# Walking the tokens ahead of a core's own in five wider tiles instead of seven, with single buffers

**Profile.** The page is one execution under the profiler, slowest core; times in us unless marked ns, Lnnn a source line. Parts: engine busy times, 40 slices in busy tenths (PEclk is TensorE's granted clock), DMA queues, the critical chain, the costliest instruction groups (busy, mean ns, idle before and its releaser), DMA issues.

```text
span 805.6 us, 16270 instructions; the slowest of 8 cores (797.4 to 805.6 us)
## 1 busy us (share of the span) xinstructions
PE 731.9 (91%) x5449; PEld 676.3 (84%) x5449; DVE 557.4 (69%) x1137; ACT 401.2 (50%) x623; POOL 221.1 (27%) x221
## 2 busy tenths in 40 slices
PE   3896798989898998999999999989999899999992
PEld 1455787979797997989989898979999899999992
DVE  2556876878786568878667776398888886665433
ACT  2237637464655547373484452445554754545430
POOL 0024645162525235224251667531000000000000
PEclk9997899999999999989999999979999999999997
DMA  7963141413131240525211233636543565446512
GB/s 199 335 209 106 54 125 34 148 64 105 54 70 37 74 139 9 150 53 164 100 56 51 76 135 105 211 105 189 177 159 105 209 215 205 151 135 180 180 38 52
DMA packets 23168, 99.98 MB, mean 124 GB/s; under 512 B 1968, under 2 KB 11440, under 8 KB 13744
## 3 DMA queue, kind: packets, MB, share of 16 engines
q1 hardware_dynamic: 23088, 98.95, 38.7%
HBM read 97.89 MB, written 1.06 MB: 123 GB/s over the span
## 4 chain that ended last, share of the span: by engine, by line
PE 71%; DVE 12%; issue 9%; ACT 5%; DMA 1%; DVEq 1%; POOL 0%; ACTq 0%; SPq 0%; POOLq 0%
PE banks L1487 51%; PE bank L1487 3%; PE banks L1648 2%; PE banks L1622 2%; PE bank L1536 2%; PE banks L1574 2%; DVE acc L1036 2%; DMA ada_raw<-ada_first 1%; ACT L645 1%; DVE dt_p L924 1%; PE banks L1747 1%; PE banks L1683 1%; DVE w_lo L1022 1%; PE banks L1706 1%; PE banks L1593 1%
## 5 line engine op out<-in xcount | busy, mean ns | idle before, releaser
L1487 PE MATMUL banks<-h_hi,wx_hi 128*128 128x260 f32 (+1 forms) x640 | 196.3, 307 | 6.4 <-DVE wx_lo L1022 6.4
L1487 PE MATMUL banks<-h_lo,wx_hi 128*128 128x260 f32 (+1 forms) x640 | 186.4, 291 | 0.0
L1487 PE MATMUL banks<-h_hi,wx_lo 128*128 128x260 f32 (+1 forms) x640 | 186.4, 291 | 0.0
L1036 DVE SCALAR_TENSOR_TENSOR acc<-banks,vecs_sb,acc 128x256 f32<-128x256 f32 (+1 forms) x246 | 117.3, 477 | 68.1 <-ACT acc L622 59.3
L1487 PE MATMUL banks<-h_hi,w_hi 128*128 128x258 f32 (+1 forms) x512 | 150.6, 294 | 2.8 <-DVE acc L1456 1.9
L1487 PE MATMUL banks<-h_hi,w_lo 128*128 128x258 f32 (+1 forms) x512 | 145.8, 285 | 0.0
L1487 PE MATMUL banks<-h_lo,w_hi 128*128 128x258 f32 (+1 forms) x512 | 145.8, 285 | 0.0
L1487 PEld LDWEIGHTS banks<-h_hi,wx_hi 128*128 128x128 f32 x640 | 126.1, 197 | 10.1 <-issue 9.5
L1487 PEld LDWEIGHTS banks<-h_lo,wx_hi 128*128 128x128 f32 x640 | 126.3, 197 | 2.3 <-issue 2.2
L1487 PEld LDWEIGHTS banks<-h_hi,wx_lo 128*128 128x128 f32 x640 | 126.0, 197 | 0.0
L558 ACT ACTIVATE w_hi<-raw 128x2048 fp32r<-128x2048 f32 (+1 forms) x59 | 104.0, 1763 | 32.3 <-PE banks L1487 21.8
(11 more groups left out here) (318 smaller groups left out, 1513.8 us busy)
## 6 DMA issues: line engine op xcount, KB each, us to landing
raw<-units SPq DMA_DIRECT2D x64, 1024.0 KB, 5.6
raw<-units SPq DMA_DIRECT2D x16, 704.0 KB, 4.0
ada_raw<-ada_first SPq DMA_DIRECT2D x8, 1024.0 KB, 21.0
x_raw<-x_pre SPq DMA_DIRECT2D x7, 1040.0 KB, 9.8
x_raw<-x_own SPq DMA_DIRECT2D x1, 1048.0 KB, 6.9
x<-x_own SPq DMA_DIRECT2D x1, 1032.0 KB, 12.9
out<-x SPq DMA_DIRECT2D x4, 258.0 KB, 5.8
wsT<-ws_t SPq DMA_DIRECT2D x1, 512.0 KB, 4.7
```

The lines of the kernel that those rows point to most:

```text
L1036: ins = V.scalar_tensor_tensor(out=a[:, 0:t], in0=bank[q % 3][:, lo:lo + t], scalar=vec("cw", 12 * (2 - back) + j), in1=a[:, 0:t], op0=ALU ...
L1487: ins = T.matmul(out, w, a, start=first and n == 0, stop=last and n == 2)
```

**Old kernel.**

- median of 3 (lowest to highest): 804.4 us (803.47 to 805.71)
- profiled execution, span of the slowest core: 805.6 us
- TensorE (PE) busy: 731.9 us, 91%
- VectorE (DVE) busy: 557.4 us, 69%
- ScalarE (ACT) busy: 401.2 us, 50%
- GpSimd (POOL) busy: 221.1 us, 27%
- share of PE in the chain that ended last: 71%
- mean granted TensorE clock of the core: 0.966
- first prefix tile begins / second begins / own tile begins: about 62 / 110 / 372 us

**Reference program.**

```python
h = rmsnorm(x, norm1_g[l]) * (1 + sc1) + sh1
proj = h @ w_in
xbc = jax.nn.silu(causal_dwconv(xbc, conv_w, conv_b))        # width 4, causal
xs, bm, cm = jnp.split(xbc, ...)
dt = jax.nn.softplus(dt_raw + dt_bias)
a_cs = jnp.cumsum(dt * a)                                     # within chunks of 128
states = jnp.einsum("bclgn,bclgrp->bcgrpn", bc, xc * decay_st[..., None])
# scan over chunks: h = h * chunk_decay + states
```

**Patch.** The 1792 prefix tokens are walked as one tile of 256 and four of 384 tokens (260 and 388 columns). In the wide tiles the low part of h is written over x, in place; x rotates through three buffers. The token-major buffers `btok` and `xdec`, double before, are single, so the two state sums of a tile come at other points. Squares are made in pairs of rows and added up by GpSimd in another order, the statistics matmul uses a transpose slot, the decays of a tile come from two matmuls instead of five (a small VectorE sum goes ahead), the dt product follows the tile's first projection. The rotating column buffers `acc` and `xT` have three slots instead of four. The four later modulation vectors are summed and transposed one per wide tile. In the own tile x is projected before C.

```diff
-PW, OW = PT + HALO, OT + HALO
-R = NCORES - 1
+OW = OT + HALO
+TOK = (2 * P,) + 4 * (3 * P,)
+R = len(TOK)
+BACK = [sum(TOK[:r + 1]) for r in range(R)]
+PW0, PW = TOK[0] + HALO, TOK[1] + HALO
...
-ADA_BESIDE = (0, 1, 2, 3, 2, 1, 3, 4)
-ADA_WHEN = {0: (8, 9), 1: (5, 7, 8, 9), 4: (9, 9), 6: (2, 3, 4, 5, 6, 7, 8, 9)}
-DECAY_AT = [5] + [4] * (R - 1)
+ADA_UNITS_BESIDE = 2 * N_ADA // LATE_MODS
+DECAY_AT = 5
+DT_FIRST = [2] + [5] * R
+HIGH_H_AT = [5] + [4] * (R - 1)
...
-        xdec = at_("xdec", [P, 2, 2, GROUP_D], F32, xd_at)
+        xdec = at_("xdec", [P, 3, GROUP_D], F32, xd_at)
-        btok = at_("btok", [P, 2, 2, 2 * P], F32, btok_at)
+        btok = at_("btok", [P, 3, 2 * P], F32, ob_at)
...
+        x_raw = [at_(f"x_raw{n}", [P, KD, PW], F32, a) for n, a in enumerate(x_at)]
+        h_lo = [at_(f"h_lo{n}", [P, KD, PW], F32R, a) for n, a in enumerate(x_at)]
...
             for r in range(1, R + 1):
                 norm_h(r)
+                split_h(r)
                 if r < R:
                     reduce(r + 1)
-                split_h(r)
...
-            def squares_x(r):
-                act.wait_ge(x_in[r % 2], 16 * (r // 2 + 1))
-                act.wait_ge(stat_mm, r)
-                A.activation(x_sq[:, :, 0:width(r)], x_raw[r % 2][:, :, 0:width(r)], ACT.Square).then_inc(sq_ok, 1)
+            def squares_x(r, pairs):
+                for pair in pairs:
...
+                    A.activation((sq_b if pair else sq_a)[:, :, 0:width(r)], x_of(r)[:, 2 * pair:2 * pair + 2, 0:width(r)],
+                                 ACT.Square).then_inc(sq_ok, 1)
...
+            def later_sums(r):
+                dve.wait_ge(da_ok, r + 1)
+                for c in range(chunks(r) - 2, -1, -1):
+                    link(V.tensor_tensor(later[:, c, :], later[:, c + 1, :], da[:, c + 1, :], ALU.add))
+                dve.sem_inc(later_ok, 1)
...
             def decay(r):
-                pe.wait_ge(da_ok, r + 1)
-                T.matmul(b_sum[:, 4, :], strict[:], da[:, 1, :], start=True, stop=False)
-                T.matmul(b_sum[:, 4, :], ones[:], later[:], start=False, stop=True)
-                T.matmul(b_sum[:, 3, :], strict[:], da[:, 0, :], start=True, stop=False)
-                T.matmul(b_sum[:, 3, :], ones[:], da[:, 1, :], start=False, stop=False)
-                T.matmul(b_sum[:, 3, :], ones[:], later[:], start=False, stop=True).then_inc(dec_mm, 1)
+                pe.wait_ge(later_ok, r + 1)
+                n = chunks(r)
+                T.matmul(b_sum[:, 3:3 + n, :], strict[:], da[:, 0:n, :], start=True, stop=False)
+                T.matmul(b_sum[:, 3:3 + n, :], ones[:], later[:, 0:n, :], start=False, stop=True).then_inc(dec_mm, 1)
...
-                for c in range(2):
-                    ins = T.matmul(pair[:, g, :], btok[:, r % 2, c, g * P:(g + 1) * P], xdec[:, g, c, :],
-                                   start=r == 0 and c == 0, stop=r == R - 1 and c == 1)
+                for c in range(chunks(r)):
+                    ins = T.matmul(pair[:, g, :], btok[:, c, g * P:(g + 1) * P], xdec[:, c, :],
+                                   start=r == 0 and c == 0, stop=r == R - 1 and c == chunks(r) - 1)
...
                 if i == 0:
-                    pe.wait_ge(h_ready, 2 * (r + 1))
-                    dt_product(r)
+                    pe.wait_ge(*h_done(r))
                 project(q)
                 if i == 0:
+                    dt_product(r)
+                if i == 1 and r:
                     transpose_dt(r)
+                if i == 3 and r:
+                    add_state(r - 1, 1)
+                if i == 9 and r < R:
+                    add_state(r, 0)
...
+                if 0 < r < R and q == stat_after(r + 1):
+                    stat(r + 1)
+                if i == 8 and 0 < r < R:
+                    mod_columns(r - 1)
```

More of the change, by code:

```diff
@@ L32 @@
 HALO = 4
-PW, OW = PT + HALO, OT + HALO
-R = NCORES - 1
+OW = OT + HALO
+TOK = (2 * P,) + 4 * (3 * P,)
+R = len(TOK)
+BACK = [sum(TOK[:r + 1]) for r in range(R)]
+assert BACK[-1] == PT * (NCORES - 1)
+PW0, PW = TOK[0] + HALO, TOK[1] + HALO
+CHUNK_NO = [sum(TOK[:r]) // P for r in range(R + 1)]
+EDGE = [None] + [next(o for o in (P, 2 * P) if (BACK[r] - o) % PT == 0) for r in range(1, R)]
+M_HALO, M_EDGE = CHUNK_NO[R], CHUNK_NO[R] + R + 1
+N_MASK = M_EDGE + R
 U = 2048
@@ L53 @@
 MOD_ORDER = (0, 1, 3, 4, 2, 5)
[L57 removed]
+LATE_MODS = 4
+SQ_PAIRS = KD // 2
 XN_PARTS = 4
@@ L76 @@
 ADA_UNIT = [n for n, k in enumerate(UNITS) if k == "ada"]
+FIRST_STREAM = W_UNIT[N_RES]
+RAW_SLOT = [(0, 1, 2, 0, 1)[n] if n < N_RES else (n - N_RES) % 2 if n < FIRST_STREAM else (n - FIRST_STREAM) % RAW
+            for n in range(len(UNITS))]
+RAW_NO = [RAW_SLOT[:n + 1].count(RAW_SLOT[n]) for n in range(len(UNITS))]
+RAW_BEFORE = [max((o for o in range(n) if RAW_SLOT[o] == RAW_SLOT[n]), default=None) for n in range(len(UNITS))]
 PER = 10
@@ L89, in conv_tile, with stat_after @@
         return r, "B", i
-    if r == R:
-        return (r, "C", i - 2) if i < 4 else (r, "x", i - 4)
+    if r == R and i >= 4:
+        return (r, "C", i - 4) if i < 6 else (r, "x", i - 4)
     return r, "x", i - 2
+def stat_after(r):
+    return (r - 1) * PER + 1
 TR = []
@@ L99 @@
         TR.append(("c", _q))
+    TR += [("st", r) for r in range(2, R + 1) if stat_after(r) == _q + 3]
 TR += [("v", h) for h in range(GH)] + [("y", k) for k in range(KD)] + [("s", h) for h in range(GH)]
@@ new lines, in build_program @@
+        state, vtok2 = at_("state", [P, D], F32, ob_at), at_("vtok2", [P, D], F32, ob_at + 4 * D)
+        seg_rhs2, cbm2, att2 = new("seg_rhs2", [P, NH, SHORT]), new("cbm2", [P, 2, SHORT]), new("att2", [P, NH, SHORT])
+        X8, OWN8 = 4 * KD * PW, 4 * KD * OW
+        even_at = area(3 * X8)
+        odd_at = area(2 * OWN8 + 4 * U)
+        assert 2 * OWN8 + 4 * U >= 2 * X8 and 16 * U + 16 * OT <= 3 * X8
+        x_at = (even_at, even_at + X8, odd_at)
+        x_raw = [at_(f"x_raw{n}", [P, KD, PW], F32, a) for n, a in enumerate(x_at)]
@@ L266, in build_program @@
         bank[7] = misc[:, :]
-        b_stat = [bank[6 if r < 2 else 7][:, 0:OW] for r in range(R + 1)]
         b_dt = bank[7][:, 264:360].rearrange("p (c h) -> p c h", h=2 * NH)
-        b_sum = bank[7][:, 360:472].rearrange("p (c h) -> p c h", h=NH)
-        b_mod = bank[7][:, 472:488]
+        b_sum = bank[7][:, 388:500].rearrange("p (c h) -> p c h", h=NH)
+        b_mod = bank[7][:, 500:508]
         b_row = [bank[3 + c][0:1, 0:2 * P] for c in range(2)]
@@ L323, in mod, with tokens, chunks, hi_of @@
             return mods[:, m + k:m + k + 1]
+        def tokens(r):
+            return OT if r == R else TOK[r]
         def width(r):
-            return OW if r == R else PW
-        def tokens(r):
-            return OT if r == R else PT
+            return tokens(r) + HALO
+        def chunks(r):
+            return 3 if r == R else TOK[r] // P
+        def hi_of(r):
+            return own_hi if r == R else h_hi[r % 2]
+        def lo_of(r):
+            return own_lo if r == R else h_lo[r % 3]
+        def x_of(r):
+            return own_x if r == R else x_raw[r % 3]
+        def x_loaded(r):
+            return x_in[r % 3], 16 * (r // 3 + 1)
+        def h_done(r):
+            return h_ready, 2 + 4 * min(r, R - 1) + 2 * (r == R)
         def raw_full(n):
-            return raw_in[n % RAW], 16 * (n // RAW + 1)
+            return raw_in[RAW_SLOT[n]], 16 * RAW_NO[n]
         def ada_done(i):
@@ L401, in load @@
             def load(n):
-                o = n - RAW
-                if o >= 0:
+                o, slot = RAW_BEFORE[n], RAW_SLOT[n]
+                if o is not None:
                     if UNITS[o] == "w":
@@ L430, in _ @@
                 n += 1
-            for r in range(2, R + 2):
+            sp.wait_ge(*low_done(2))
+            sp.dma_start(x_raw[2][:], x_pre_d[1]).then_inc(x_in[2], 16)
+            load(n)
+            load(n + 1)
+            n += 2
+            for r in range(3, R + 2):
                 if r <= R:
[L433 to L436, removed]
+                    sp.wait_ge(pj_done, PER * (r - 2))
+                    sp.dma_start(x_of(r)[:], x_own_d if r == R else x_pre_d[r - 1]).then_inc(x_in[r % 3], 16)
+                for _ in range(ADA_UNITS_BESIDE if r <= R else 2):
                     load(n)
@@ L471, in reduce @@
                 w = width(r)
[L472 to L477, removed]
+                for pair in range(1, SQ_PAIRS):
+                    pool.wait_ge(sq_ok, SQ_PAIRS * (r - 1) + pair + 1)
+                    if pair > 1:
+                        pool.wait_ge(ssum_ok, SQ_PAIRS * (r - 1) + pair - 1)
+                    G.tensor_tensor(sq_a[:, :, 0:w], sq_a[:, :, 0:w], sq_b[:, :, 0:w], ALU.add).then_inc(ssum_ok, 1)
+                pool.wait_ge(ssum_ok, SQ_PAIRS * r - 1)
+                G.tensor_tensor(sq_a[:, 0, 0:w], sq_a[:, 0, 0:w], sq_a[:, 1, 0:w], ALU.add).then_inc(ssum_ok, 1)
             def norm_h(r):
@@ L488, in split_h @@
             def split_h(r):
```

(120 more changed lines are left out.)

313 lines of the change are left out of this document (165 added, 148 removed).

**After the run.** The kernel now needs 2.1% more time.

The changed kernel took 822.2 us (median of 6), the kernel before 804.3 us beside it; the ratio is 1.021, with an interval of 1.018 to 1.025. (Some executions of either kernel, up to 843.9 us, had the cores of one die at a lower clock throughout; the ratio leaves them out.) The profiled execution spans 821.1 us.

A forecast was written before the change was run, and what follows sets the result against it. TensorE was taken to set the pace in the prefix tiles. Savings of 6.6 (fixed matmul time), 0.9 (columns), 6.4 (two tiles' idle time) and 5 (dt room), minus 5 at the start, gave about 14 us less: 789 us, range 779 to 799.

The forecast's parts named there:

- The fixed part of a matmul: TensorE's column tiles: 12.8 ns per matmul independent of width; 512 matmuls fewer save 6.6 us, 8 columns less 0.9 us.
- in the four that stay the chain has 1.4 times the room: Small dt steps in the four wide tiles: length hardly grows with the tile, so about 5 us less TensorE idle time.
- Denser streaming may cost a little clock: TensorE's clock with wider matmuls: a possible small loss, given no size in the sum.
- The start: First tile, still 256 tokens, must hide GpSimd's longer making of h for 388 columns: 5 us lost.
- Single buffers and the moved state sums: Single token-major buffers in the tiles: should cost little, as the state sums were moved to match; no us given.
- The other side that it named: First tile's rsqrt-to-h chain 10 us longer, single buffers 3 us waiting per wide tile, clock falling: 811 us; slower: 0.08.

**Why the prediction was wrong.**

**The direction.** It said 789 us with a range to 799; measured were 822.2 us, 15.5 us more than before on the slowest cores where about 14 us less were forecast. The main cause is VectorE's queue in the third to sixth step of each wide tile. There the change put the dt steps, which used to start earlier, and the root passes of the next tile, which used to be done before dt, on top of each other, and GpSimd's scaling of x over the last dt steps. TensorE waits for what stands behind: in the second wide tile 4.5 us at the sum into the state and 1.8 us for the decays, and its clock fell to half (0.50) in the first wait. The walk through the prefix tiles from the second on, forecast 18.9 us shorter, became 3.5 us longer. With dt started one step earlier the ratio to the kernel before went from 1.021 to 1.009. With the root passes moved behind most of the dt steps too (and ScalarE's high part of h one step later) it went to 0.987 (795.9 us), with the widths, the buffers and the place of the state sums as the change has them; TensorE's waits in the walk fell from 26.4 to 5.3 us, and the walk took 237 us in the mean of the cores instead of 260 before. So wider tiles do save what was forecast for them, where VectorE's queue lets them. The other 12 us of the loss lie outside the walk: 8.3 at the start and 3.6 from the own tile on.

**The fixed part of a matmul: right, a little too large.** The forecast was that 512 fewer matmuls with 12.8 ns each of width-independent time give 6.6 us, and 8 columns less 0.9 us. A wide column of 24 took 4.23 to 4.25 us in undisturbed stretches, 176.9 ns for one, that is 15 ns over 161.7 ns, the 388 columns at one per clock of 2.4 GHz as the forecast reckoned. By that, 1536 matmuls of 121.2 ns became 1024 of 176.9 ns: 5.0 us instead of 7.5. Two wide columns in the chain of waits of the changed kernel (start us, us, what):

```profile
235.61 4.24 PE banks L1573 x24
240.17 4.23 PE banks L1573 x24
```

**The step that failed: "in the four that stay the chain has 1.4 times the room".** It claimed 6.4 us from two tiles fewer, and 5 us more because the dt chain would fit better in a longer tile. It took the place of dt in the tile as given. The change had moved it: from the start of the tile, the first dt step on VectorE came after 7.8 us before and after 14.8 us now, and the decays ran on TensorE after 25.1 and after 43.2 us. Nor did it ask what else had been moved into the same steps, though the diff says so (root passes in the third and fourth step of a tile, formerly over the end of one tile and the start of the next). Instead of less, TensorE waited more in a tile: 6.3 us in the second wide one, 3.0 us in the second full tile of before (1.4 and 1.1 at the transposes, 0.5 for the decays). VectorE's average, two thirds of the span before and after, hides this; in slices of 3 us it is busy for 89% to 100% between the two waits.

**The clock was mentioned, and not costed.** "Denser streaming may cost a little clock" had the reason upside down: the clock fell where TensorE stood still. Waits of 1.1 and 1.4 us in the second full tile of the kernel before left it at 1.00, and waits of 2.8 and 2.0 us in two of its other tiles were followed by 0.50; so were the waits of 4.4 us in the wide tiles. The length of the wait alone does not decide it: the 3.7 us in the last wide tile left the clock at 1.00 on core 5, where the tile took 62.1 us, and were followed by 0.50 on core 0, where it took 63.8 us. In all, the clock was at 0.50 for 27 us of the walk, and for 14 us in the kernel before.

**The start: a loss, but not by the wider h.** Forecast were 5 us for GpSimd's longer work on a wider h behind a narrow first tile; the second tile started 8.3 us later (118.2 for 109.8 us). From the start of GpSimd's scaling until h was there it took 20.0 us, against 19.5 before: the scaling and the low part did grow, but a piece of work that stood between them before was no longer there, GpSimd's sum of the squares (before, core 4, and after, core 5):

```profile
90.32 5.61 POOL L485 TENSOR_TENSOR x_raw<-x_raw,rst 128x520 f32<-128x520 f32 x4 [7.04 <-DVE rst L838]
95.90 4.74 POOL L476 TENSOR_TENSOR x_sq<-x_sq 128x520 f32<-128x520 f32 x4
...
98.19 8.16 POOL L542 TENSOR_TENSOR x_raw<-x_raw,rst 128x776 f32<-128x776 f32 x4 [8.78 <-DVE rst L912]
106.32 6.82 POOL L551 TENSOR_TENSOR h_lo<-x_raw,h_hi 128x388 fp32r<-128x388 f32 x6
```

The loss lies ahead of it, as the scaling began 7.9 us later: ScalarE squared in pairs and waited 2.1 us twice for GpSimd's additions before it made the weights that TensorE needed. Putting the later squares behind the weights, on top of the early dt and the late root, made the first tile 3.1 us shorter on all cores. Where the rest was lost was not settled.

**Single buffers and the moved state sums: cheap in the wide tiles, not in the own one.** They were forecast to cost little. In the kernel with the early dt and the late root they are unchanged, the waits at the state sum in its wide tiles are 0.3 us or less each, and it beats the kernel before. But in the own tile TensorE waits 3.8 us at the state sum in the changed kernel, and 5.9 us where dt is early; in the kernel before it never waited there. Making the xdec of that sum ahead of the third convolution gave nothing with dt as the change has it (1.025 instead of 1.021), as the wide tiles waited elsewhere instead. With the early dt it gave 1.003 instead of 1.009, all of it from the own tile on: 433 to 436 us instead of 442 to 444 us. The forecast put nothing on this stretch.

**The other side that it named** (waits of 3 us per wide tile and a falling clock, 811 us) was close to what happened in direction, but it put the waits on the buffers, which the two moves on VectorE's queue refute for the wide tiles, lengthened the making of h, which took 0.5 us more, and gave slower a chance of 8 in 100.

**What to carry to other kernels.**

When a tile gets wider, do not scale the waits of the old tile: write down for each step of the new tile what the engine with the fullest queue has in front of the operation that the bottleneck waits for, and check that a chain of small operations has not moved towards the next one. If moving one item in that queue only moves the wait to the item behind it, the queue is the limit and not the item. Look at the stretch behind the loop as well: the same move that gave nothing in the wide tiles took a wait of 5.9 us out of the own one. A wait on TensorE of several us should be costed with a slow clock behind it.

**What the runs showed of the hardware.**

Small VectorE operations with both inputs in SBUF took over six times as long while GpSimd worked on large SBUF operands: two dt steps on 48 columns took 3.41 and 3.18 us during the scaling, against 0.52 us for the same two outside, while VectorE's convolution step, whose main input is in PSUM, kept its 0.60 us between them. The Trainium skill, "SBUF — State Buffer", section "SBUF: two separate sides", describes an exclusive lock on a port pair that the two engines share, taken among others by a VectorE operation with two SBUF inputs against a GpSimd operation that reads SBUF; these rows agree with it. Read so, the price of a small step is nearly the length of the GpSimd instruction under way, not its own size: 1.6 to 1.7 us for instructions of 1.8 us. The change had made these GpSimd instructions 1.5 times as long (1.18 us each in a tile of before).
